# Hybrid decoder layer on eight cores: the attention mask as stationary operand, memory keys and values among the fill work, weights and spatial products reordered

## The diff under test

Four parts. The mask stays in its natural layout (queries on partitions) and is itself the stationary operand of the masking matmul, with the identity as moving operand; before, it was transposed on TensorE in tiles, copied by VectorE, and multiplied by a stationary identity. The key and value projections of the memory tokens become 16 more fills of 16 matmuls with 256 columns each, whose results go to DRAM and are read back when the memory branch starts; each of their eight weight loads serves two such units. The late weights change slots and order: the query weights of the memory branch are asked for during the last part of the attention stage, and the second branch weight and the first merge gate's weight ahead of the gMLP values' layer norm on GpSimd. The spatial products run three blocks behind the gMLP values, not two.

```diff
-        self.negmT = m.tile("negmT", [32, 128], BF16)
+        self.negm = m.tile("negm", [SEQ], BF16)
...
-        self.negc = [m.tile(f"negc{i}", [1024], BF16) for i in range(2)]
+        m.top = junk_top + 4096
...
+        self.kmraw = m.tile("kmraw", [8, 256], F32)
...
-    FILL = (2, 4, 5, 6, 8, 9, 11, 12, 23)
-    GATE0 = 48
-    NFILL = 80
-
-    def mask_ticks(self, i):
-        return [("mask", i, c8) for c8 in range((4 * (i + 1) + 7) // 8)]
+    FILL = (2, 4, 6, 10, 14, 10, 12, 13, 25)
+    KM0, VM0, AU0, AZ0, GATE0 = 16, 24, 32, 48, 64
+    NFILL = 96
...
+    def fill_kind(self, u):
+        return "bz" if u < self.KM0 else "km" if u < self.VM0 else "vm" if u < self.AU0 else "au" if u < self.AZ0 else "az" if u < self.GATE0 else "gate"
+
     def fill_where(self, u):
 
         if u < 16:
-            return 0, u % 8, slice(u // 8 * 512, (u // 8 + 1) * 512)
-        n = u % 16 if u < self.GATE0 else u - self.GATE0
-        return min(u // 16, 3), n // 2, slice((n % 2) * 512, (n % 2 + 1) * 512)
+            return u % 8, slice(u // 8 * 512, (u // 8 + 1) * 512)
+        n = u - {"km": self.KM0, "vm": self.VM0, "au": self.AU0, "az": self.AZ0, "gate": self.GATE0}[self.fill_kind(u)]
+        return n // 2, slice((n % 2) * 512, (n % 2 + 1) * 512)
...
     def fill_load(self, u):
-        return u // 2 if u < 16 else 8 + (u - 16) // 4
+        return u // 2 if u < self.AU0 else 16 + (u - self.AU0) // 4
 
     def fill_last(self, q):
 
-        return 2 * q + 1 if q < 8 else 16 + 4 * (q - 8) + 3
+        return 2 * q + 1 if q < 16 else self.AU0 + 4 * (q - 16) + 3
...
-        wc = c % 2 * 128
-        i = e.matmul(self.bank(self.banks.of(("fill", u))), lhsT=self.wf[self.fill_load(u) % 2][:, k, wc:wc + 128], rhs=self.hT[:, k, hs], start=(k == 0), stop=(k == 15))
+        w, b = self.wf[self.fill_load(u) % 2], self.bank(self.banks.of(("fill", u)))
+        if kind == "km":
+            i = e.matmul(b[:, 0:256], lhsT=w[:, k, u % 2 * 128:u % 2 * 128 + 128], rhs=self.memT[:, k, :], start=(k == 0), stop=(k == 15))
+        elif kind == "vm":
+            i = e.matmul(b[:, 0:256], lhsT=self.memT[:, k, u % 2 * 128:u % 2 * 128 + 128], rhs=w[:, k, :], start=(k == 0), stop=(k == 15))
+        else:
+            wc = c % 2 * 128
+            i = e.matmul(b, lhsT=w[:, k, wc:wc + 128], rhs=self.hT[:, k, hs], start=(k == 0), stop=(k == 15))
         if k == 15:
             i.then_inc(self.PE.mark("fill", u), 1)
...
+    def sp_fill(self, e, u):
+        kind, z = self.fill_kind(u), self.zr[u % 2]
+        if kind in ("km", "vm", "gate"):
+            e.wait_ge(*self.ACT.at("filled", u))
+            if kind == "km":
+                e.dma_start(out=self.km_d[u - self.KM0], in_=z.bitcast(F32)).then_inc(self.GOUT[u % 2].mark(u), 16)
+            elif kind == "vm":
+                c = (u - self.VM0) // 2 * 256
+                e.dma_start(out=self.vm_d[u % 2][:, c:c + 256], in_=z[:, 0:256]).then_inc(self.GOUT[u % 2].mark(u), 16)
+            else:
+                e.dma_start(out=self.g_d[u - self.GATE0], in_=z).then_inc(self.GOUT[u % 2].mark(u), 16)
...
-        n8s = [min(8, nt - c8 * 8) for c8 in range((nt + 7) // 8)]
-        for c8 in range(len(n8s) + 1):
-            if c8 < len(n8s):
-                n8 = n8s[c8]
-                if c8 >= 2:
-                    e.wait_ge(*self.PE.at("mT", i, c8 - 2))
-                e.tensor_scalar(out=self.negc[c8 % 2][:, 0:n8 * 128], in0=S[:, c8 * 1024:c8 * 1024 + n8 * 128], scalar1=thr, scalar2=-30000.0, op0=ALU.is_lt, op1=ALU.mult).then_inc(DVE.mark("negc", i, c8), 1)
-            if c8 >= 1:
-                d, n8 = c8 - 1, n8s[c8 - 1]
-                e.wait_ge(*self.PE.at("mT", i, d))
-
-                if i >= 1 and d == 0:
-                    e.wait_ge(*self.PE.at("sum", i - 1, 8 * i - 1))
-                pb = self.bank_bf(self.banks.of(("mT", i, d)))
-                e.tensor_copy(out=self.negmT[:, d * 8:d * 8 + n8, :], in_=pb[:, 0:n8 * 128].rearrange("p (c t) -> p c t", c=n8)).then_inc(DVE.mark("negmT", i, d), 1)
-
-    def pe_mask(self, e, i, c8):
-        n8 = min(8, 4 * (i + 1) - c8 * 8)
-        b, before = self.banks.take(("mT", i, c8), (self.DVE, "negmT", i, c8), (6, 7 if i < NB - 2 else 4)[c8 % 2])
-        if before:
-            e.wait_ge(*before[0].at(*before[1:]))
-        e.wait_ge(*self.DVE.at("negc", i, c8))
-        pb = self.bank_bf(b)
-        for t8 in range(n8):
-            m = e.transpose(out=pb[:, t8 * 128:(t8 + 1) * 128], in_=self.negc[c8 % 2][:, t8 * 128:(t8 + 1) * 128], identity=self.ident)
-        m.then_inc(self.PE.mark("mT", i, c8), 1)
...
-        e.wait_ge(*self.DVE.at("negmT", i, kt // 8))
-        e.matmul(lg4, lhsT=self.ident, rhs=self.negmT[:, kt, :].unsqueeze(1).to_broadcast([128, 4, 128]), start=False, stop=True).then_inc(self.PE.mark("logit", i, n), 1)
+        e.wait_ge(*self.DVE.at("negm", i, kt // 8))
+        e.matmul(lg4, lhsT=self.negm[:, kt * 128:(kt + 1) * 128], rhs=self.ident.unsqueeze(1).to_broadcast([128, 4, 128]), start=False, stop=True).then_inc(self.PE.mark("logit", i, n), 1)
...
+            elif kind == "fill" and i == self.NFILL - 2 and n == 0:
+
+                self.pool_weight(e, "mq", 0)
+                self.pool_weight(e, "mq", 1)
...
-        w["km", 0] = (0, self.w_mkv, 0, ("fill", self.NFILL - 1))
-        w["vm", 0] = (1, self.w_mkv, 1024, ("masked", 7))
-        w["mq", 0] = (2, self.w_in, O_MQ, ("sum", 7, 63))
-        w["km", 1] = (0, self.w_mkv, 512, ("km", "raw", 1, 1))
-        w["vm", 1] = (1, self.w_mkv, 1536, ("vm", 0, 1))
-        w["mq", 1] = (0, self.w_in, O_MQ + 512, ("km", "raw", 3, 1))
-        w["mz", 0] = (1, self.w_in, O_MZ, ("vm", 1, 1))
-        w["mz", 1] = (2, self.w_in, O_MZ + 512, ("mq", "raw", 3, 1))
+        w["mq", 0] = (1, self.w_in, O_MQ, ("masked", 7))
+        w["mq", 1] = (0, self.w_in, O_MQ + 512, ("fill", self.NFILL - 1))
+        w["mz", 0] = (2, self.w_in, O_MZ, ("sum", 7, 63))
+        w["mz", 1] = (1, self.w_in, O_MZ + 512, ("mq", "raw", 3, 1))
         w["av", 0] = (0, self.w_in, O_AV, ("mq", "raw", 7, 1))
-        w["av", 1] = (1, self.w_in, O_AV + 512, ("M", "z", 7))
+        w["av", 1] = (2, self.w_in, O_AV + 512, ("M", "z", 7))
         for q in range(12):
             if q % 3:
-                slot = q % 3 - 1
-                free = ("A", "v", 7, slot) if q < 3 else ("y", 8 * (q - 3) + 7)
-                w["g", q] = (slot, self.w_in, (O_GM, O_GA)[slot] + q // 3 * 512, free)
+                free = (("M", "z", 15), ("A", "v", 7, 0))[q - 1] if q < 3 else ("y", 8 * (q - 3) + 7)
+                w["g", q] = (2 - q % 3, self.w_in, (O_GM, O_GA)[q % 3 - 1] + q // 3 * 512, free)
...
-    NORMS = [("km", 0), ("km", 1)] + [("mq", u) for u in range(4)] + [("km", 2), ("km", 3)] + [("mq", u) for u in range(4, 8)]
+    NORMS = [("mq", 0), ("mq", 1), ("km", 0), ("km", 1), ("mq", 2), ("mq", 3), ("km", 2), ("km", 3)] + [("mq", u) for u in range(4, 8)]
...
+    def raw_of(self, site, u, dc):
+        return self.kmraw[:, 2 * u + dc, :] if site == "km" else self.bank(self.banks.of((site, "raw", u, dc)))
...
     def pe_mem(self, e):
-        self.pe_km(e, 0)
-        self.pe_km(e, 1)
+        self.pe_mq(e, 0)
         self.pe_otr(e, NB - 1, 1)
-        self.pe_vm(e, 0)
+        self.pe_mq(e, 1)
+        self.pe_mnorm(e, "mq", 0)
+        self.pe_mq(e, 2)
+        self.pe_mnorm(e, "mq", 1)
         self.pe_mnorm(e, "km", 0)
+        self.pe_mq(e, 3)
         self.pe_mnorm(e, "km", 1)
-        for u in range(4):
-            self.pe_mq(e, u)
-            if u >= 1:
-                self.pe_mnorm(e, "mq", u - 1)
-        self.pe_km(e, 2)
+        self.pe_mnorm(e, "mq", 2)
+        self.pe_mq(e, 4)
         self.pe_mnorm(e, "mq", 3)
-        self.pe_km(e, 3)
-        self.pe_vm(e, 1)
         self.pe_mnorm(e, "km", 2)
+        self.pe_mq(e, 5)
         self.pe_mnorm(e, "km", 3)
-        for u in range(4, 8):
-            self.pe_mq(e, u)
-            if u >= 5:
-                self.pe_mnorm(e, "mq", u - 1)
+        self.pe_mnorm(e, "mq", 4)
+        self.pe_mq(e, 6)
+        self.pe_mnorm(e, "mq", 5)
+        self.pe_mq(e, 7)
+        self.pe_mnorm(e, "mq", 6)
         self.pe_ml(e, 0)
         self.pe_mnorm(e, "mq", 7)
...
-        for name in (("mq", 0), ("km", 1), ("vm", 1), ("mq", 1), ("mz", 0), ("mz", 1), ("av", 0)):
+        for name in (("mz", 0), ("mz", 1), ("av", 0)):
...
+    def sp_mem(self, e):
+        e.dma_start(out=self.kmraw, in_=self.km_d.rearrange("u p n -> p u n")).then_inc(self.KV.mark("km"), 16)
+        e.dma_start(out=self.vm, in_=self.vm_d.rearrange("m p n -> p m n")).then_inc(self.KV.mark("all"), 16)
...
         self.pool_wbr(e, 0)
+        self.pool_wbr(e, 1)
+        self.pool_weight(e, "g", 1)
         for i in range(NB):
             t1 = self.vt[i % 3]
             e.wait_ge(*self.DVE.at("vn", i))
             e.tensor_tensor(out=t1, in0=t1, in1=self.lng, op=ALU.mult).then_inc(self.POOL.mark("vg", i), 1)
             e.wait_ge(*self.POOL.at("vg", i))
```

(58 more changed lines are left out.)

87 lines of the change are left out of this document (30 added, 57 removed).

## The computation

```python
# A: gMLP, chunk 128
u = gelu(a_u); v = layer_norm(gelu(a_v)); ws = tril(spatial_w)
sg = einsum('gts,bcsgd->bctgd', ws, vr) + spatial_b       # spatial products
y_a = (u * sg * silu(a_z)) @ w_branch_a
# B: sparse attention; per block of 128 queries
score = sum_h iw * relu(iq . ik) / 8, causal
sel = top 256 of score                                     # others masked out
p = softmax(q . k / sqrt(128) over sel); y_b = ((p @ v) * silu(b_z)) @ w_branch_b
# M: cross-attention to 256 memory tokens, 4 heads of 256
km, vm = split(rms_norm(mem) @ w_mem_kv); km = rms_norm(km)
p = softmax(rms_norm(m_q) . km / 16); y_m = ((p @ vm) * silu(m_z)) @ w_branch_m
x = x + (sig(g_a)*y_a + sig(g_b)*y_b + sig(g_m)*y_m) @ w_out
```

## The kernel as it stood

| | |
|---|---|
| Time, median of 3 runs | 1939.21 us (1938.71 to 2005.43) |
| Profiled execution: time, span of the slowest core | 1938.85 us, 1937.3 us |
| Busy share of PE, DVE, ACT, POOL | 89%, 48%, 47%, 20% |
| Chain that ended last, by engine | PE 70%, DVE 11%, issue 6%, DMA 6%, ACT 5% |
| PE busy and granted clock, 600 to 700 us | 87.72 of 100 us, 0.93 |
| 1000 to 1100 us | 96.76 of 100 us, 1.00 |
| 1100 to 1200 us | 81.03 of 100 us, 0.88 |
| 1200 to 1250 us | 37.30 of 50 us, 0.86 |
| 1350 to 1400 us | 44.70 of 50 us, 1.00 |
| 1400 to 1450 us | 22.57 of 50 us, 0.69 |
| 1500 to 1937 us | 431.00 of 437 us, 1.00 |

### One profiled run, no edit

One profiled execution on the slowest core, in us unless ns is written; L12 is line 12 of the kernel. 1 busy time (PEld: TensorE's weight loads), 2 busy tenths in 40 slices (PEclk: granted clock), 3 DMA queues, 4 the chain that ended last, 5 costly groups with the idle time before them and its releaser, 6 DMA issues.

```text
span 1937.3 us, 31084 instructions; the slowest of 8 cores (1910.7 to 1937.3 us)
## 1 busy us (share of the span) xinstructions
PE 1726.7 (89%) x10144; PEld 838.2 (43%) x10144; DVE 923.2 (48%) x1426; ACT 902.2 (47%) x1522; POOL 386.4 (20%) x522
## 2 busy tenths in 40 slices
PE   3999999687888989989999978799759999999999
PEld 2777554222323343433554544344324444444444
DVE  3888443387594949679399301022741212121111
ACT  3888336567767787877771542283401010101000
POOL 0344644001101012110000010012523232322100
PEclk8999999788898999989999988899979999999999
DMA  9658872353412303112207646824086545455582
GB/s 198 220 194 217 142 113 64 53 71 55 55 23 33 44 13 44 23 31 42 34 4 124 102 82 99 130 45 76 1 131 98 104 70 105 71 103 126 90 214 77
DMA packets 169737, 170.53 MB, mean 88 GB/s; under 512 B 23920, under 2 KB 155248, under 8 KB 164976
## 3 DMA queue, kind: packets, MB, share of 16 engines
q0 software_dynamic: 122160, 94.87, 34.5%
q1 hardware_dynamic: 42528, 64.21, 10.8%
q10 hardware_dynamic: 4896, 9.46, 1.4%
HBM read 246.60 MB, written 16.78 MB: 136 GB/s over the span
## 4 chain that ended last, share of the span: by engine, by line
PE 70%; DVE 11%; issue 6%; DMA 6%; ACT 5%; POOL 1%; DVEq 0%; ACTq 0%; POOLq 0%; SPq 0%
PE ps L359 41%; PE ps L995 10%; DVE junkb L1131 6%; PE ps L1053 5%; PE ps L1171 3%; PE ps L1187 3%; PE ps L1173 3%; PE ps L1070 2%; ACT relu L1085 2%; DMA wl<-w_in 2%; DMA wkv<-w_in 2%; DMA wbr<-w_m 1%; DVE xs L592 1%; PE ps L446 1%; ACT P L1205 1%
## 5 line engine op out<-in xcount | busy, mean ns | idle before, releaser
L1131 DVE TENSOR_SCALAR_CACHE_REDUCE junkb<-S,bis 128x512 uint8<-128x512 f32 (+7 forms) x160 | 416.9, 2606 | 0.2 <-issue 0.2
L359 PE MATMUL ps<-hT,wl 128*128 128x512 bf16 x1536 | 352.2, 385 | 37.4 <-DMA wl<-w_in 22.2
L995 PE MATMUL ps<-hT,wf 128*128 128x512 bf16 x1280 | 327.5, 389 | 1.4 <-ACT rsum L1220 1.2
L1085 ACT ACTIVATE relu<-ps 128x1024 bf16<-128x1024 f32 x288 | 287.9, 1026 | 64.9 <-PE ps L1070 34.1
L359 PEld LDWEIGHTS ps<-hT,wl 128*128 128x128 bf16 x1536 | 151.9, 99 | 224.9 <-issue 48.9
L1757 ACT ACTIVATE sg<-ps 128x512 f32<-128x512 f32 x64 | 38.2, 597 | 329.0 <-PE ps L359 328.9
L1053 PE MATMUL ps<-ikT,iqb 64*128 64x512 bf16 x576 | 134.2, 463 | 64.0 <-ACT relu L1085 45.5
L1785 DVE TENSOR_TENSOR sg<-ps,sg 128x512 f32<-128x512 f32 x64 | 44.3, 692 | 300.7 <-PE ps L359 282.2
L995 PEld LDWEIGHTS ps<-hT,wf 128*128 128x128 bf16 x1280 | 107.1, 99 | 156.5 <-issue 65.7
L1205 ACT ACTIVATE P<-ps 128x512 bf16<-128x512 f32 x288 | 160.7, 604 | 11.5 <-PE ps L1187 2.1
L1171 PE MATMUL ps<-qb,kT 128*128 128x512 bf16 x288 | 109.7, 381 | 20.6 <-ACT P L1205 20.6
(11 more groups left out here) (199 smaller groups left out, 2083.8 us busy)
## 6 DMA issues: line engine op xcount, KB each, us to landing
x<-xall SPq DMA_DIRECT2D x32, 1024.0 KB, 5.1
wl<-w_in POOLq DMA_DIRECT2D x14, 2048.0 KB, 20.0
wf<-w_in POOLq DMA_DIRECT2D x24, 1024.0 KB, 10.1
wq<-w_in POOLq DMA_DIRECT2D x4, 2048.0 KB, 24.6
wl<-w_mkv POOLq DMA_DIRECT2D x4, 2048.0 KB, 29.8
wl<-w_out POOLq DMA_DIRECT2D x4, 2048.0 KB, 20.7
xo<-xown SPq DMA_DIRECT2D x32, 256.0 KB, 6.6
y<-ot ACTq DMA_DIRECT2D x32, 256.0 KB, 3.3
```

Source lines behind the costliest of these rows:

```text
L359: i = e.matmul(self.bank(b)[:, 0:n], lhsT=lhs(k), rhs=rhs(k), start=(k == 0), stop=(k == kc - 1))
L995: i = e.matmul(self.bank(self.banks.of(("fill", u))), lhsT=self.wf[self.fill_load(u) % 2][:, k, wc:wc + 128], rhs=self.hT[:, k, hs], start ...
L1085: e.activation(out=self.relu_of(i, n), in_=self.psum[:, b0:b0 + 2, :], func=AF.Relu).then_inc(self.ACT.mark("relu", i, n), 1)
L1131: e.tensor_scalar(out=self.junkb[:, 0:nk], in0=Sv, scalar1=mid, scalar2=0.5 - TOPK, op0=ALU.is_ge, op1=ALU.add, accum_out=cnt).then_inc(DV ...
```

## On the chip

The kernel now needs 1.0% less time.

The changed kernel took 1921.37 us (median of 4 runs, 1919.6 to 1922.59) against 1939.21 us for the kernel before on the same chip (three runs, 1938.71 to 1946.01): ratio 0.9898, 95% interval 0.9884 to 0.9913, so 1.0% faster. The forecast was 4.5% faster. In some runs the cores of one or both dies show a lower granted clock and the time is longer; such runs (2005.43 us for the kernel before) are left out of all times and ratios here.

What follows compares the result with a forecast made beforehand. The prediction took TensorE to bound the kernel where the change acts, losing time there to waits for weights. It summed 1939 - 113 + 12 + 20 = 1858 us, less 6 for late loads on existing waits: 1852 us, range 1828 to 1882.

Steps and rivals of the forecast that it cites:

- 113 us gained: Time taken off the path: weight waits about 60 us, key and value projections 28, clock 18, spatial products about 7.
- 26 paid: Cost in the attention stage: 12 us more TensorE work plus 20 us of late loads, less 6 on existing waits.
- the waits for weights: Memory branch and start of merge: loads of 19.3, 19.4 and 27.1 us asked for sooner, about 60 of 66 us gone.
- the spatial products' 7: gMLP values: spatial products three blocks on save about 7 us of waits for the layer norm.
- The clock: Low granted clock around the weight waits, 0.86 to 0.88 and 0.69, gives back some 18 us more.
- The transposes: Attention stage: the mask's transposes leave, saving 14.1 us of busy time and 1.9 us of idle time.
- The projections in the attention stage: Key and value projections leave the memory branch and add their 28 us to TensorE's work in the attention stage.
- 20 of late loads, less 6: Blocks 3 and 4: about ten loads each late by some 2 us, 20 us; 6 us fall on existing waits.
- the waits for the ReLU: Attention stage: 36 us of waits, mostly in steps without fills, were taken to absorb none of the added work.
- The fills moved to make room: Attention stage: only two more fills in the last block were named, counted within the 12 us of added work.
- 12 us of added work: Attention stage: 28 us of projections come in, transposes of 14.1 us busy and 1.9 idle leave; TensorE has 12 more.
- The way to a slower kernel: Ten small loads hold TensorE and its clock 13 us each: 142 us against 113, 1968 us; slower by over 2%: 0.01.

## Looking back

### Why the prediction was right in its direction and wrong in its size

**The main cause.** The forecast was 1852 us and the time 1921. The forecast had 113 us gained and 26 paid; on the slowest cores 66 were gained and 43 paid. The larger part of the miss is the gain, because the waits for weights were priced too high. On top of that, moving the key and value projections among the fills of the attention stage was nearly an exchange: the memory branch got 42 us shorter (129.9 to 87.8, medians of the cores) and the attention stage 42 us longer (781.2 to 823.1). Of that lengthening 39.8 us are the projections with their loads (against a kernel that gives every block the same number of other fills and leaves the projections in the memory branch), 6.6 us the other fills, placed later to make room for them, and the new mask gives 4.5 us back. What is left of the gain is the work around the merge (4.8 and 13.9 us off two stretches; asking earlier for the second branch weight and running the spatial products three blocks behind, by themselves, measured 0.9926 of the kernel before) and a memory branch that takes nearly the same time on all cores. A kernel with the new mask, the early branch weight and the later spatial products, but without the moved projections, the shifted fills and the new order of the other weights, took 1934.7 us against 1920.5, with runs from 1923.8 to 1947.4. The early query weights without the moved projections were not tried, so how much of the 42 us off the memory branch each gave is read from the traces alone.

**The waits for weights, taken at 60 us: this step failed first.** The forecast added three DMA pieces of the chain of waits, 19.3, 19.4 and 27.1 us, as time that TensorE loses. A piece of the chain runs from the issue of a load to its landing, and TensorE had other work for part of it. By the waits of TensorE itself those loads held it for 22.2 and 15.1 us, 37.3 in all. Of the forecast 67 us of idle time, with the spatial products' 7, only 34.5 went (idle time of the memory branch 31.6 to 15.0 us, of the values 4.0 to 0, of the merge's start 28.8 to 14.8). Much of what is left is idle behind new releasers: 10.3 us for VectorE's normalised queries, 13.7 us for VectorE and the spatial products.

**The clock, taken at 18 us back: nearly nothing came.** The busy time of the memory branch fell by 30.2 us, and the projections that left it had been 31.5 us of it; the query projections, which stayed, were busy for 65.7 us before and 66.9 after. At the merge's start the busy time fell by 0.4 us. The waits did not vanish but became shorter ones, and the granted clock there went only from 0.85 to 0.90 and from 0.72 to 0.74.

**The transposes, taken at 14 to 16 us saved.** The new mask alone shortened the attention stage by 4.5 us. More than half of the transposes stood in the first eight steps of an index round, which have no fills, and where TensorE waits for the ReLU. Putting 144 idle ones back into the changed kernel cost 4.3 us. Without them the granted clock at the start of block 6's round fell from 0.91 to 0.66 over 20 us. Busy time on a busy engine was taken for time on the path.

**The projections in the attention stage, taken at 28 us plus 20 of late loads, less 6.** The sum held, 42 us forecast and 39.8 measured, but by luck, since its terms were off both ways. The projections were busy for 39.4 us and not 28, at a granted clock of 0.84 to 0.87 in their rounds. Between a kernel with the other fills placed alike and no projections among them and the changed one, both on their slowest cores, TensorE's busy time rose by 33.5 us and its idle time by only 9.2 (693.4 busy of 784.3 us, 726.9 of 827.0), although 15.5 us of waits for the projections' loads came in: other waits shrank, so the waits for the ReLU did absorb something. And the loads: there are eight of them, not ten; TensorE waited for them in three waits of 4.4 to 5.4 us, not in ten of 2; leaving them out gave back 13.1 us of the stage, with a wait of 5.9 us for the weights of the next fills in their place.

**The fills moved to make room, taken at nothing.** The forecast named two more units in the last block as part of its 12 us of added work, but 28 less 14.1 less 1.9 is 12 without them. The other units move as well: placed as in the change, without the projections, they cost 6.6 us, since a unit costs 4.3 to 8.5 us in blocks 5 to 7 and saves 2.9 to 4.4 in blocks 3 and 4.

**The way to a slower kernel** (small loads as late as the large ones, 13 us each) did not come: they landed 11.3 us after their issue (median).

Besides the 66 us gained and 43 paid, the slowest cores have 5 us more ahead of and behind these stages, whose cause was not tried. The size of the gain was wrong, its sign right.

### What to carry to other kernels

Price a late load by the idle time of the engine that waits for it, not by the length of its piece in the chain, and then ask which releaser stands next behind it. Work moved out of a stage that waits into one that is 89% busy is exchanged, not hidden: look for steps in which the engine really idles, as the first eight of each index round here. The transposes, more than half of which stood there, cost 4.3 us for 14.7 us of busy time. The projections were not tried there. Where filler work is put within a stage counts too: the same matmuls of 512 columns, spread over a round's steps, went with a round of 59.0 us, and standing together with one of 77.6, 7.4 of them a wait for weights. On several cores the slowest sets the time, so making loads early enough can pay also by the spread that it removes.

### What the runs showed of the hardware

Less work on TensorE did not shorten a stretch, and its clock fell with it: with 240 matmuls left out, both times without the projections' loads, the index round of block 4 took 77.6 us instead of 78.0, at a granted clock of 0.65 instead of 0.87 (waits for weights, 7.4 and 5.9 us, are in both). With the projections gone altogether and the same matmuls of 512 columns spread over the steps, it took 59.0 us at 0.86. The records know only two levels, 1.2 and 2.4 GHz; a mean of 0.65 is time at either. The Trainium skill, page "TensorE: Matmul & The Clock Gate", section on the HAM clock gate, says that "the default state is throttled, and activity releases the throttle"; the traces agree: the round with less work has the lower clock, and 144 transposes whose results nobody reads raised the attention stage's clock from 0.937 to 0.947 and cost 4.3 us for 14.7 us of busy time.

The weight loads, which convert float32 to bf16 on the way, took 9.5 to 11.3 us (medians) for the 1024 KB that they write, with eight cores at work. By the fit in the Trainium skill, page "DMA: Bandwidth & Descriptors", section on the anatomy of one DMA (2.0 us and 436 KB per us), an estimate is 4.4 us for the 1024 KB written and 6.8 us for the 2048 KB that they read as float32; the traces have more than either, and the measurement decides.

What late loads cost differs by core: in the kernel before TensorE waited for the same two query loads 12.5 us on core 0 and 22.2 on core 5, and their memory branches took 120.8 and 134.7 us. Once the loads were early, and the projections out, the branch took 86.0 to 88.0 us on all eight.
